# Experts' gate and up with four column sets on four array groups and block transposes on VectorE, and an earlier first norm

## Chip, cores and metric

The kernel runs on one core of a Trainium2 chip. The metric is the device time of one launch in microseconds, as the median of several runs. A profile is one execution of its own. PE is TensorE (PEld its weight loads), DVE is VectorE, ACT ScalarE, POOL GpSimd and SP the engine that issues most loads.

## What is computed

One inference step of a decoder trunk of two layers over 320 tokens (256 of a prompt, 8 x 8 of samples), all in fp32, D_MODEL = 1024, D_FF = 2816. Each layer has a mixer of four recurrent branches, a channel mixer (a dense SwiGLU in layer 0, eight SwiGLU experts with the two best of each token in layer 1) and a gated embedding.

```python
def swiglu(x, wg, wu, wd):
    return (jax.nn.silu(x @ wg) * (x @ wu)) @ wd

def moe_swiglu(x, w_router, wg, wu, wd):
    logits = (x @ w_router).astype(F32)
    top_v, top_i = lax.top_k(logits, TOP_K)
    top_w = jax.nn.softmax(top_v, axis=-1)
    combine = jnp.einsum('blk,blke->ble', top_w, jax.nn.one_hot(top_i, N_EXPERTS, dtype=F32)).astype(x.dtype)
    y = jnp.zeros_like(x)
    for e in range(N_EXPERTS):
        y = y + combine[..., e:e + 1] * swiglu(x, wg[e], wu[e], wd[e])
    return y

def trunk(x, p, states, prm):
...
    for l in range(DEPTH):
...
        mix, new = mixer_block(rmsnorm(h, prm['g_mix'][l]), st, wl, lb_all[l])
        h = h + mix
        u = rmsnorm(h, prm['g_ffn'][l])
...
```

## The kernel before

Every engine has a program of its own, written out by hand, and waits on semaphores; the order within an engine is the order of the code. Activations lie with channels on partitions (`h`, `u`: eight tiles of 128 x 320), weights come from HBM as slabs of up to 1 MB (128 x 2048 fp32) that SP loads in a fixed order.

**The start.** `h` comes by four loads, two from SP and two from ACT, which then loads the head of `cst` (ONES and EPS). ACT squares the eight tiles (L1485), PE sums them over the channels with ONES (L669, `norm_tile`) and, since `norm_and_raw` alternates, multiplies the first raw tile with slab 0 between the sums (L708, `raw_tile`: the projection of `h` scaled by its gain, before the norm's factor is known). Then come the root (ACT L1495), the reciprocal (DVE L1942), the products with it (L1945, L1952, L1955), and the remaining projection tiles on `u` (PE L684, `linear`, called by `proj`), two 128-channel tiles to a slab. ACT evacuates each tile (L1566, L1567); PE may begin tile i when tile i - 2 is evacuated (`proj_ev`). The convolution of the tiles is DVE's (L2017 to L2024, after the copies of the halo at L2003) and its silu ACT's (L1518), which stands in ACT's order ahead of the next evacuation. POOL issues eight small loads of the layer (L571 to L578: `wsm`, `sconv` and six states, 2.8 MB) after the reciprocal, then clears rows in HBM (L554, 4.6 MB). DVE waits for all eight (`layer_in`, L1996) ahead of the halo, and PE ahead of the small gate projection (L821), in which four column groups of the array take four channel tiles at a time.

**The experts.** In layer 1 each expert handles 96 tokens (`CAP`) in one turn, three token sets of 32 (`TW`). Its weights are 35 slabs (`N_X`): in three stages of 4 x 256, 4 x 256 and 4 x 192 columns four column sets of gate and four of up (a slab each), and eleven slabs of down. Ten slots hold slabs (`RX`: five of `ring`, five in `mix`); `slot_plan` orders them by `released`, and SP (L507) loads slab n into the slot that is free first, waiting on `slab_done` (`x_free`).

PE works on 128 x 32 pieces of the array: the moving operand is a slab's columns, the stationary one 32 tokens of `xg`, and the four column groups of the array write four groups of 32 PSUM partitions. `half_round` is 8 channel tiles k of four matmuls each: three token sets on the column set `wa` (L1296) and one token set on the fourth column set `wb` (L1297). A round is a half round of gate and one of up; three rounds make a stage, nine (`RND`) an expert. ACT takes the silu of gate (L1798), DVE multiplies with up (L2555, `product`), and PE turns the 128 x 256 result by two transposes into `PJ` (L1305, L1307, `hid_turn`), after the gate half of the next round. ACT copies the turned blocks to `hidT` (L1807 to L1814, `take_hid`). `down` (L1327, L1328) takes 22 blocks of `hidT` as stationary operands against three times 256 columns, and ACT copies the results (L1823, L1824). Ahead of it PE turns the rows of the next expert (`turn_in`, L1260), which POOL has loaded; POOL stores an expert's rows after `take_y` (L633). In the last expert PE also turns back the rows that were combined (`turn_back`, L1273), between half rounds.

```python
for k in range(KT):
    for t in range(3):
        mmul(out[TW * t:TW * t + TW, :], xg[:, k, TW * t:TW * t + TW], wa[:, k, :], start=(k == 0), stop=(k == KT - 1))
    last = mmul(out[3 * TW:, :], xg[:, k, TW * a:TW * a + TW], wb[:, k, :], start=(k == 0), stop=(k == KT - 1))
```

## Time and profile before

| | us |
|---|---|
| median of 3 runs (lowest to highest) | 2111.53 (2110.81 to 2112.23) |
| the profiled execution, its own time | 2109.59 |
| its span, first to last instruction | 2107.4 |
| PE busy in the span | 2049.3 |
| DVE busy in the span | 719.9 |
| ACT busy in the span | 407.7 |

The span has 52493 instructions. An fp32 matmul appears as two records, one for each pass. Records of matmuls overlap, so the pace of PE is the distance from one start to the next, not a record's length. PEclk in a window is TensorE's granted clock as a share of the higher of its two levels (1.2 and 2.4 GHz).

### The profile page before, as it was taken

The page shows a single profiled execution, that of the slowest core. Times are in us where ns is not written, and L with a number is a line of the kernel's source. Part 1 is how long each engine was busy: PE and PEld are TensorE (multiplying, and loading weights), DVE is VectorE, ACT ScalarE, POOL GpSimd, SP SyncE. Part 2 cuts the span into 40 slices and gives each one's busy share as a digit, 9 for nine tenths or more (in the row PEclk, how much of TensorE's full clock was granted, in tenths as well). Part 3 has the DMA queues.
Part 4 walks back from the last instruction along what each step waited for, and adds up shares of the span by engine and source line. Part 5 has one row for each costly group of instructions (what it writes and reads, how often), then busy time and mean ns, then how long its engine had stood idle before and what let it go on. Part 6 is the DMA issues. An engine that isn't in the chain of part 4 may idle for free.

```text
span 2107.4 us, 52493 instructions
## 1 busy us (share of the span) xinstructions
PE 2049.3 (97%) x24075; PEld 1485.1 (70%) x24075; DVE 719.9 (34%) x1555; ACT 407.7 (19%) x860; POOL 77.9 (4%) x112
## 2 busy tenths in 40 slices
PE   6999999999999999999999999999999999999987
PEld 4777667767999986777667766666666865666655
DVE  4353454444776555453454433000000000000214
ACT  2411442211000013212542112101101110111112
POOL 1000000000000001000000001000000000000101
PEclk9999999999999999999999999999999999999998
DMA  8222222233333434222122234999999999999960
GB/s 346 101 69 84 83 93 81 82 140 120 140 139 135 148 140 165 92 81 95 63 92 94 96 126 183 411 411 387 383 394 368 413 374 412 375 385 406 390 252 26
DMA packets 68131, 441.09 MB, mean 209 GB/s; under 512 B 8160, under 2 KB 10464, under 8 KB 24000
## 3 DMA queue, kind: packets, MB, share of 16 engines
q1 hardware_dynamic: 59936, 408.58, 50.0%
q0 software_dynamic: 7280, 28.36, 3.6%
q8 instruction: 192, 3.15, 0.6%
q10 hardware_dynamic: 688, 0.72, 0.1%
q14 instruction: 35, 0.29, 0.0%
HBM read 419.96 MB, written 17.67 MB: 208 GB/s over the span
## 4 chain that ended last, share of the span: by engine, by line
PE 94%; DVE 2%; issue 1%; ACT 1%; DMA 1%; POOL 0%; SPq 0%; DVEq 0%; ACTq 0%; POOLq 0%
PE PJ L684 30%; PE Q L1296 18%; PE Q L1208 7%; PE Q L1327 7%; PE PJ L1208 5%; PE Q L1328 4%; PE Q L1297 4%; PE PJ L809 3%; PE Q L695 3%; PE Q L708 1%; PE Q L690 1%; PE PJ L1305 1%; PE Q L972 1%; PE Q L987 1%; PE Q L788 1%
## 5 line engine op out<-in xcount | busy, mean ns | idle before, releaser
L684 PE MATMUL PJ<-u,ring 128*128 128x320 f32 x2112 | 601.8, 439 | 13.8 <-ACT mix L1567 9.3
L684 PEld LDWEIGHTS PJ<-u,ring 128*128 128x128 f32 x2112 | 398.4, 192 | 183.8 <-issue 21.8
L1296 PE MATMUL Q<-ring,mix 128*32 128x256 f32 (+1 forms) x4224 | 290.8, 361 | 0.9 <-ACT mix L1792 0.9
L1297 PE MATMUL Q<-mix 128*32 128x256 f32 (+1 forms) x1344 | 281.3, 363 | 0.0
L2555 DVE TENSOR_TENSOR mix<-mix,Q 128x256 f32<-128x256 f32 (+1 forms) x72 | 28.7, 399 | 666.7 <-PE Q L1297 660.4
L1296 PEld LDWEIGHTS Q<-ring,mix 128*32 128x32 f32 x4224 | 174.0, 110 | 69.6 <-issue 6.7
L1297 PE MATMUL Q<-ring,mix 128*32 128x256 f32 (+1 forms) x960 | 197.8, 361 | 0.0
L1296 PE MATMUL Q<-mix 128*32 128x256 f32 (+1 forms) x2688 | 190.0, 363 | 0.2 <-issue 0.2
L1297 PEld LDWEIGHTS Q<-mix 128*32 128x32 f32 x1344 | 143.2, 110 | 8.9 <-issue 0.5
L1296 PEld LDWEIGHTS Q<-mix 128*32 128x32 f32 x2688 | 107.1, 110 | 56.2 <-issue 5.3
L1327 PE MATMUL Q<-mix 128*32 128x256 f32 x1728 | 130.6, 379 | 0.6 <-issue 0.6
L1328 PE MATMUL Q<-mix 128*32 128x256 f32 x576 | 129.1, 379 | 0.0
L1297 PEld LDWEIGHTS Q<-ring,mix 128*32 128x32 f32 x960 | 104.4, 110 | 10.3
L1327 PE MATMUL Q<-ring,mix 128*32 128x256 f32 x1440 | 107.3, 379 | 0.0
L1328 PE MATMUL Q<-ring,mix 128*32 128x256 f32 x480 | 106.5, 379 | 0.0
L1798 ACT ACTIVATE mix<-Q 128x256 f32<-128x256 f32 (+1 forms) x72 | 26.3, 366 | 402.5 <-PE Q L1297 402.5
L1327 PEld LDWEIGHTS Q<-mix 128*32 128x32 f32 x1728 | 73.3, 110 | 23.5 <-issue 2.6
L809 PE MATMUL PJ<-BR,ring 128*128 128x320 f32 x256 | 81.8, 452 | 4.8 <-issue 3.4
L1327 PEld LDWEIGHTS Q<-ring,mix 128*32 128x32 f32 x1440 | 64.2, 110 | 24.9
L1328 PEld LDWEIGHTS Q<-mix 128*32 128x32 f32 x576 | 62.2, 109 | 23.0
L1599 ACT ACTIVATE mix<-PJ 128x320 f32<-128x320 f32 x76 | 33.2, 437 | 224.1 <-PE PJ L684 210.1
L684 PE MATMUL PJ<-mix,ring 128*128 128x320 f32 x256 | 69.8, 434 | 2.3 <-DVE mix L2058 2.3
(499 smaller groups left out, 2612.3 us busy)
## 6 DMA issues: line engine op xcount, KB each, us to landing
ring<-in_slabs_dram SPq DMA_DIRECT2D x122, 1024.0 KB, 4.8
ring<-in_xslabs_dram SPq DMA_DIRECT2D x110, 1024.0 KB, 10.4
mix<-in_xslabs_dram SPq DMA_DIRECT2D x106, 1024.0 KB, 10.6
ring<-in_xslabs_dram SPq DMA_DIRECT2D x38, 768.0 KB, 8.7
mix<-in_xslabs_dram SPq DMA_DIRECT2D x26, 768.0 KB, 8.0
xrows<-BR POOLq DMA_DIRECT2D x3, 896.0 KB, 17.4
stg<-xrows POOLq DMA_DIRECT2D x7, 384.0 KB, 11.5
yrows<-mix POOLq DMA_DIRECT2D x7, 384.0 KB, 7.9
```

Source lines behind the costliest of these rows:

```text
L684: last = mmul(out, w[:, k, j * 128:(j + 1) * 128], rhs[:, k, :], start=(k == 0), stop=(k == KT - 1))
L690: last = mmul(out[LN[i], q, tk(b)], src[LN[i], q, tk(b)], ID[LN[i], LN[i]], start=True, stop=True)
L695: last = mmul(out[LN[i], q, tk(b)], lhs[LN[i], q, tk(b)], rhs[LN[i], q, tk(b)], start=True, stop=True)
L809: last = mmul(PJ[:, prod_bank(i), 0:T], w[:, k_, t * 128:(t + 1) * 128], x[:, k_, :], start=(k_ == 0), stop=(k_ == 1))
L1208: last = mmul(out, lhs(j), rhs[:, j, :], start=(opens and first and j == 0), stop=(closes and end and j == j1 - j0 - 1))
L1296: mmul(out[TW * t:TW * t + TW, :], xg[:, k, TW * t:TW * t + TW], wa[:, k, :], start=(k == 0), stop=(k == KT - 1))
L1297: last = mmul(out[3 * TW:, :], xg[:, k, TW * a:TW * a + TW], wb[:, k, :], start=(k == 0), stop=(k == KT - 1))
L1327: mmul(Y[q][TW * t:TW * t + TW, :], hidT[:, f, TW * t:TW * t + TW], w[:, r, cols], start=first, stop=end)
L1328: last = mmul(Y[q][3 * TW:, :], hidT[:, f, TW * q:TW * q + TW], w[:, r, 768:1024], start=first, stop=end)
L1599: av(sg(m), PJ[:, i % 2 if i >= 32 else 0, 0:T], ACT.Sigmoid).then_inc(gat_act, 1)
L1798: av(sgx[:, bank, 0:w], (Q0, Q1)[bank][:, 0, 0:w], ACT.Silu).then_inc(x["silu"], 1)
L2555: v.tensor_tensor(hidr[:, bank, 0:w], sgx[:, bank, 0:w], (Q0, Q1)[bank][:, 1, 0:w], ALU.mult).then_inc(x["hid"], 1)
```

## The change

**Gate and up.** `group` replaces `half_round`: the four column groups of the array take the same 32 tokens (set g) and four different column sets, each from its own slab. Three passes over the token sets do gate for the stage, three more up. Gate's results lie in three PSUM banks (`GATE`), up's in three others (`UP`). A group needs four slabs, and a stage's four gate slabs come free together, as do its four up slabs.

**The turn.** The result of a group has 32 tokens of a column set in each group of 32 partitions. DVE multiplies as before and then transposes in blocks of 32 x 32 straight into `hidT`; `hid_turn` on PE and `take_hid` on ACT are gone. The rows of down's weights are put in the order that follows from it (`ff_rows`, on the host, as the columns are).

**The start.** DVE sets ONES and EPS by memset, ACT loads its table with a square of one column ahead, PE runs 12 matmuls of 128 columns on ONES, and `norm_and_raw` does all eight sums before the raw tiles. POOL issues the layer's loads when slab 0 is there. `gates_in` and `halo_in` are semaphores of their own for `wsm` and `sconv`; the states are waited for at their first use by PE. The clearing of rows waits for DVE's first DeltaNet normalisation (`rn`).

```diff
 def gate_done(r):
-    return 8 * (r // 3) + (1, 3, 6)[r % 3]
+    return 8 * (r // 3) + (1, 2, 4)[r % 3]
 
 
 def up_done(r):
-    return 8 * (r // 3) + (2, 4, 8)[r % 3]
+    return 8 * (r // 3) + 4 + (1, 2, 4)[r % 3]
 
 
 def released(i):
@@ -72,8 +72,7 @@
     s, j = divmod(i, 8)
     if s >= len(WID):
         return i + 1
-    r = 3 * s + (2 if j < 2 else j // 2 - 1)
-    return up_done(r) if j % 2 else gate_done(r)
+    return 8 * s + (4 if j < 4 else 8)
...
+        GATE = [Q0[:, 0, :], Q0[:, 1, :], Q1[:, 0, :]]
+        UP = [Q1[:, 1, :], PJ[:, 0, :], PJ[:, 1, :]]
+        YB = [Q2[:, 0, 0:256], Q2[:, 1, 0:256], Q1[:, 0, 0:256]]
...
                 else:
-                    pool.wait_ge(*norm_dve.at(0, "rstd"))
-                pool.dma_start(wsm[:], wsm_d[l]).then_inc(layer_in, 16)
-                pool.dma_start(sconv[:], st_conv[l]).then_inc(layer_in, 16)
+                    pool.wait_ge(slab_in[0], 16)
+                pool.dma_start(wsm[:], wsm_d[l]).then_inc(gates_in, 16)
+                pool.dma_start(sconv[:], st_conv[l]).then_inc(halo_in, 16)
...
+                if l == 0:
+                    pool.wait_ge(clear_set, 1)
+                    pool.wait_ge(*gd_dve.at(l, "rn"))
+                    clear_rows(xrows, CAP, NE * CAP)
+                    clear_rows(yrows, (NE - 1) * CAP, ROWS)
...
             def norm_and_raw(k, n, i0):
 
+                if k == 0:
+                    for i in range(KT):
+                        norm_tile(k, i)
+                    take(n)
+                    raw_tile(k, n, 0, 0, KT)
+                    raw_tile(k, n, 1, 0, KT)
+                    return
...
+                    pe.wait_ge(ones_set, 1)
+                    for i in range(N_WARM):
+                        mmul(Q2[:, 0, 0:128], ONES, ONES, start=True, stop=True)
...
-                pe.wait_ge(layer_in, PER_L_IN * (l + 1))
+                pe.wait_ge(gates_in, 16 * (l + 1))
...
-                def half_round(x, e, c0, r, up, bank):
-
-                    s, a = divmod(r, 3)
+                def group(x, e, c0, r, up):
+
+                    s, g = divmod(r, 3)
                     w = WID[s]
-                    wb = ready(x, e, c0, 8 * s + up)[:, 0:8 * w].rearrange("p (k c) -> p k c", k=KT)
-                    wa = ready(x, e, c0, 8 * s + 2 + 2 * a + up)[:, 0:8 * w].rearrange("p (k c) -> p k c", k=KT)
-                    out = (Q0, Q1)[bank][:, up, 0:w]
+                    if up:
+                        pe.wait_ge(x["hid"], e * RND + (c0 * RND + r - 2))
+                    else:
+                        pe.wait_ge(x["silu"], e * RND + (c0 * RND + r - 2))
+                    slabs_ = [ready(x, e, c0, 8 * s + 4 * up + q)[:, 0:8 * w].rearrange("p (k c) -> p k c", k=KT) for q in range(4)]
+                    out = (GATE, UP)[up][g]
                     for k in range(KT):
-                        for t in range(3):
-                            mmul(out[TW * t:TW * t + TW, :], xg[:, k, TW * t:TW * t + TW], wa[:, k, :], start=(k == 0), stop=(k == KT - 1))
-                        last = mmul(out[3 * TW:, :], xg[:, k, TW * a:TW * a + TW], wb[:, k, :], start=(k == 0), stop=(k == KT - 1))
-                    last.then_inc(x["slab_done"], 2 if a == 2 else 1)
-
-                def hid_turn(x, e, c0, r, bank):
-
-                    s, a = divmod(r, 3)
-                    pe.wait_ge(x["hid"], e * RND + (c0 * RND + r + 1))
-                    pe.wait_ge(x["hidt"], e * RND + (c0 * RND + r - 1))
-                    nc.tensor.transpose(PJ[:, bank, 0:128], hidr[:, bank, 0:128], ID)
-                    w = 128 if s < 2 else 64
-                    nc.tensor.transpose(PJ[0:w, bank, 128:256], hidr[:, bank, 128:128 + w], ID).then_inc(x["hidt_pe"], 1)
-
-                def down(x, e, c0, bank):
+                        for q in range(4):
+                            last = mmul(out[TW * q:TW * q + TW, 0:w], xg[:, k, TW * g:TW * g + TW], slabs_[q][:, k, :],
+                                        start=(k == 0), stop=(k == KT - 1))
+                    last.then_inc(x["slab_done"], 2 if g == 2 else 1)
...
-                        for r in range(RND):
-                            bank = (RND * e + r) % 2
-                            if r == 0:
-                                pe.wait_ge(main["xg"], e + 2)
-                            if e and r == 1:
-                                pe.wait_ge(main["yg"], e + 1)
-                            pe.wait_ge(main["hid"], e * RND + RND + r - 1)
-                            half_round(main, e, 1, r, 0, bank)
-                            if r:
-                                hid_turn(main, e, 1, r - 1, 1 - bank)
-                            if e == NE - 1:
-                                for k in BACK[r]:
-                                    turn_back(k)
-                            half_round(main, e, 1, r, 1, bank)
+                        pe.wait_ge(main["xg"], e + 2)
+                        for s in range(len(WID)):
+                            for r in range(3 * s, 3 * s + 3):
+                                if e and r == 2:
+                                    pe.wait_ge(main["yg"], e + 1)
+                                group(main, e, 1, r, 0)
+                            for r in range(3 * s, 3 * s + 3):
+                                if e == NE - 1:
+                                    for k in BACK[r]:
+                                        turn_back(k)
+                                group(main, e, 1, r, 1)
...
                     act.wait_ge(warm_set, 1)
+                    av(warm[:, :], warm[:, :], ACT.Square)
...
+            v.memset(ONES, 1.0).then_inc(ones_set, 1)
             v.memset(warm[:, :], 1.0).then_inc(warm_set, 1)
+            v.memset(EPSC[:, 0:1], EPS)
+            v.memset(EPSC[:, 1:2], 64 * EPS).then_inc(ones_set, 1)
...
-                dve.wait_ge(layer_in, PER_L_IN * (l + 1))
+                dve.wait_ge(halo_in, 16 * (l + 1))
...
-                def product(x, e, c0, r, bank):
-                    w = WID[r // 3]
+                def product(x, e, c0, r):
+                    s, g = divmod(r, 3)
+                    w = WID[s]
                     dve.wait_ge(x["silu"], e * RND + (c0 * RND + r + 1))
                     dve.wait_ge(x["slab_done"], e * N_X + (c0 * N_X + up_done(r)))
-                    dve.wait_ge(x["hidt_pe"], e * RND + (c0 * RND + r - 1))
-                    v.tensor_tensor(hidr[:, bank, 0:w], sgx[:, bank, 0:w], (Q0, Q1)[bank][:, 1, 0:w], ALU.mult).then_inc(x["hid"], 1)
+                    v.tensor_tensor(hidr[:, r % 2, 0:w], sgx[:, g, 0:w], UP[g][:, 0:w], ALU.mult).then_inc(x["prod"], 1)
+                    dve.wait_ge(x["prod"], e * RND + (c0 * RND + r + 1))
+                    v.transpose(hidT[:, 8 * s:8 * s + w // TW, TW * g:TW * g + TW],
+                                hidr[:, r % 2, 0:w].rearrange("p (b c) -> p b c", c=TW)).then_inc(x["hid"], 1)
 
...
 def ff_columns():
 
+    at = 0
     out = []
-    for s in range(2):
-        at = [1024 * s + 256 * a for a in range(4)]
-        out += [np.arange(c, c + 256) for c in (at[3], at[0], at[1], at[2])]
-    for a in (3, 0, 1, 2):
-        out.append(np.concatenate([np.arange(2048 + 128 * a, 2176 + 128 * a), np.arange(2560 + 64 * a, 2624 + 64 * a)]))
+    for w in WID:
+        out.append([np.arange(at + w * q, at + w * q + w) for q in range(4)])
+        at += 4 * w
     return out
+
+
+def ff_rows():
+
+    return np.concatenate([np.concatenate([c[TW * b:TW * b + TW] for c in cols]) for cols in ff_columns()
+                           for b in range(len(cols[0]) // TW)])
```

At the start PE's order is this before, from its first instruction (`mix` holds the squares, `u` the scaled `h`, `ring` the slab):

```order
L669 MATMUL Q<-mix,cst 128x320 [waits ones_in,norm_act,slab_in0]
L669 MATMUL Q<-mix,cst 128x320 [waits norm_act]
L708 MATMUL Q<-u,ring 128x320 [waits scaled]
L669 MATMUL Q<-mix,cst 128x320 [waits norm_act]
...
L708 MATMUL Q<-u,ring 128x320 [waits scaled] x10
L684 MATMUL PJ<-u,ring 128x320 [waits norm_dve,proj_ev,slab_in1]
```

and now:

```order
L741 MATMUL Q<-cst 128x128 [waits ones_set]
L741 MATMUL Q<-cst 128x128 x11
L672 MATMUL Q<-mix,cst 128x320 [waits norm_act] x8
L711 MATMUL Q<-u,ring 128x320 [waits scaled,slab_in0]
L711 MATMUL Q<-u,ring 128x320 [waits scaled] x15
L687 MATMUL PJ<-u,ring 128x320 [waits norm_dve,proj_ev,slab_in1]
```

The eight sums (L669, now L672) stand ahead of the sixteen raw matmuls (L708, now L711), and the wait for slab 0 has moved from the first sum to the first raw matmul.

In the experts PE comes before from the end of the second gate half, over the turn, to the first up half (`PJ` takes the turned blocks, `Q` the results; the slots are in `ring` and `mix`):

```order
L1296 MATMUL Q<-ring,mix 32x256 x3
L1297 MATMUL Q<-ring,mix 32x256
L1305 MATMUL PJ<-cst,mix 128x128 [waits x_hidt,x_hid]
L1307 MATMUL PJ<-cst,mix 128x128
L1296 MATMUL Q<-mix 32x256 [waits x_slab_in5,x_slab_in1]
L1296 MATMUL Q<-mix 32x256 x2
L1297 MATMUL Q<-ring,mix 32x256
```

and now over the first stage's gate groups into its first up group:

```order
L1312 MATMUL Q<-ring,mix 32x256 [waits x_slab_in1,x_slab_in2,x_slab_in0,x_slab_in3,x_silu,x_xg]
L1312 MATMUL Q<-ring,mix 32x256 x31
L1312 MATMUL Q<-ring,mix 32x256 [waits x_slab_in2,x_slab_in1,x_slab_in3,x_slab_in0,x_silu]
L1312 MATMUL Q<-ring,mix 32x256 x31
...
L1312 MATMUL Q<-ring,mix 32x256 [waits x_slab_in6,x_slab_in5,x_slab_in7,x_slab_in4,x_hid]
```

No transpose is left between the groups, and each group waits for four slabs where a half round waited for two.

## Rows read from the trace of the kernel before

**Rows 1.** The page, engines' busy time with shares, and shares of the chain that ended last.

```profile
PE 2049.3 (97%) x24075; PEld 1485.1 (70%) x24075; DVE 719.9 (34%) x1555; ACT 407.7 (19%) x860; POOL 77.9 (4%) x112
PE 94%; DVE 2%; issue 1%; ACT 1%; DMA 1%; POOL 0%; SPq 0%; DVEq 0%; ACTq 0%; POOLq 0%
```

**Rows 2.** Windows in the experts: length, each engine's busy time, PEclk, DMA share, GB/s.

```profile
1320.00:1400.00 80.00, 80.00 (x1516) 51.75 (x1512) 3.17 (x8) 9.75 (x36) 0.81 (x2) 1.00 1.02 414
1430.00:1440.00 10.00, 10.00 (x179) 6.12 (x182) 0.42 (x1) 1.35 (x6) 0.00 (x0) 1.00 0.82 295
1440.00:1450.00 10.00, 10.00 (x228) 7.38 (x220) 0.78 (x2) 1.25 (x5) 0.00 (x0) 1.00 0.96 368
1560.00:1570.00 10.00, 10.00 (x192) 5.49 (x184) 0.00 (x0) 0.00 (x0) 0.00 (x0) 1.00 1.02 422
```

**Rows 3.** Waits of the DMA queue SP over the span: total, times, longest (us).

```profile
SPq L507 <- PE Q L1297: 426.4, 144, 8.5
```

**Rows 4.** Timeline of POOL: row stores at the start of the second and last expert.

```profile
1399.76 0.53 POOL L633 DMA_DIRECT2D yrows<-mix  x1 [71.02 <-ACT mix L1824]
1948.93 0.51 POOL L633 DMA_DIRECT2D yrows<-mix  x1 [90.28 <-ACT mix L1824]
```

**Rows 5.** Timeline of PE: a half round of 256 columns, two turns, the next half round.

```profile
1403.77 0.38 PE L1297 MATMUL Q<-mix 128*32 128x256 f32 x1
1407.02 0.38 PE L1297 MATMUL Q<-mix 128*32 128x256 f32 x1
1407.38 0.33 PE L1305 MATMUL PJ<-cst,mix 128*128 128x128 f32 x1
1407.76 0.40 PE L1297 MATMUL Q<-ring,mix 128*32 128x256 f32 x1
```

**Rows 6.** Timeline of ACT: two gates of 192 columns a round apart.

```profile
1443.79 0.33 ACT L1798 ACTIVATE mix<-Q 128x192 f32<-128x192 f32 x1 [5.79 <-PE Q L1297]
1449.52 0.33 ACT L1798 ACTIVATE mix<-Q 128x192 f32<-128x192 f32 x1 [4.94 <-PE Q L1297]
```

**Rows 7.** DMA from 1310 to 1400 us; and loads from 1264 to 1312 us (size, us to landing).

```profile
DMA packets 5763, 37.31 MB, mean 415 GB/s; under 512 B 661, under 2 KB 661, under 8 KB 2295
ring<-in_xslabs_dram SPq DMA_DIRECT2D x4, 1024.0 KB, 4.7
```

**Rows 8.** Timeline of PE: four column groups with four different moving tiles.

```profile
49.75 1.28 PE L821 MATMUL Q<-u,wsm 128*32 128x320 f32 x16
```

**Rows 9.** Groups of instructions: DVE, busy time and mean ns, idle time before.

```profile
L2555 DVE TENSOR_TENSOR mix<-mix,Q 128x256 f32<-128x256 f32 (+1 forms) x72 | 28.7, 399 | 666.7 <-PE Q L1297 660.4
L2199 DVE TENSOR_TENSOR mix<-mix,Q 128x640 f32<-128x640 f32 (+1 forms) x12 | 9.1, 755 | 0.4
```

**Rows 10.** Chain that ended last, start of the program: start, us, what.

```profile
9.90 2.50 PE Q L669 x4
14.17 0.54 PE Q L708 x2
19.59 0.54 ACT rstd L1495
26.52 12.09 DMA stmm<-in_st_mlm_dram
42.81 7.01 PE PJ L684 x16
51.03 4.50 PE PJ L684 x16
```

**Rows 11.** Timeline of ACT and PE at the start.

```profile
6.35 2.98 ACT L1485 ACTIVATE mix<-h 128x320 f32<-128x320 f32 x8
24.77 5.55 PE L684 MATMUL PJ<-u,ring 128*128 128x320 f32 x20
```

**Rows 12.** Waits up to 60 us: engine, line, waited for, total, times, longest.

```profile
PE PJ L684 <- ACT mix L1567: 9.3, 1, 9.3
```

**Rows 13.** Window of the first tile after the wait: the same columns as rows 2.

```profile
42.80:49.80 7.00, 6.99 (x20) 4.41 (x24) 5.93 (x21) 1.33 (x4) 0.00 (x0) 0.64 0.97 402
```

More of the change, by code:

```diff
@@ L1326, in down @@
                                 for t in range(3):
-                                    mmul(Y[q][TW * t:TW * t + TW, :], hidT[:, f, TW * t:TW * t + TW], w[:, r, cols], start=first, stop=end)
-                                last = mmul(Y[q][3 * TW:, :], hidT[:, f, TW * q:TW * q + TW], w[:, r, 768:1024], start=first, stop=end)
+                                    mmul(YB[q][TW * t:TW * t + TW, :], hidT[:, f, TW * t:TW * t + TW], w[:, r, cols], start=first, stop=end)
+                                last = mmul(YB[q][3 * TW:, :], hidT[:, f, TW * q:TW * q + TW], w[:, r, 768:1024], start=first, stop=end)
                         last.then_inc(x["slab_done"], 1)
@@ L2927 @@
             for e in range(NE):
-                for cols in ff_columns():
+                for four in ff_columns():
                     for part in ("w_ex_gate", "w_ex_up"):
-                        m = cut_columns(xslabs, m, w[part][0, e], cols)
+                        for cols in four:
+                            m = cut_columns(xslabs, m, w[part][0, e], cols)
+                down = w["w_ex_down"][0, e][ff_rows()]
                 for c in range(FT // 2):
-                    m = cut_rows(xslabs, m, w["w_ex_down"][0, e][c * 256:(c + 1) * 256])
+                    m = cut_rows(xslabs, m, down[c * 256:(c + 1) * 256])
         n = cut(slabs, n, w["w_ple_gate"][l])
```

122 lines of the change are left out of this document (45 added, 77 removed).

## The prediction

> **What bounds the kernel now.** I read the page first, for the shares of the engines and of the chain that ended last: PE is busy 97% of the span and carries 94% of the chain [rows 1]. So only PE time, or a gap in it, is worth anything. The change touches two stretches: the experts (from about 1306 to 2043 us) and the first 50 us.
>
> In the experts the windows show PE without a gap (80.00 of 80.00 us), and the DMA engines almost as full: a share of 1.02 at 414 GB/s from 1320 to 1400, later falls to 295 and 368 GB/s and returns to 422 [rows 2]. The falls are slots: the loads waited 426 us in 144 pieces for PE to finish with a slab [rows 3]. PE sets the pace and DMA is close behind it. The pace is 91.5 us for an expert: the six row stores between 1399.76 and 1948.93 are (1948.93 - 1399.76) / 6 apart [rows 4].
>
> At the start the chain shows three things in order: PE starts at 9.90 us with the squares' sums cold, these alternate with the first raw tile so that the root comes at 19.59, and then 12.09 us pass until the last of eight small loads lands [rows 10]. PE's wait of 9.3 us is the outcome [rows 12].
>
> **The change, part by part: the experts.** An fp32 matmul is two passes. The passes of a half round of 256 columns start (1407.02 - 1403.77) / 15 = 0.217 us apart, so its 16 take 3.47 us [rows 5]. A half round of 192 columns takes 2.60 (a round of 5.73, less the turns of 0.52, halved [rows 6]). A pass holds four matmuls, one on each column group, and after the change it still does: 9 rounds x 2 x 8 x 2 passes, of the same widths. Gate and up thus keep 12 x 3.47 + 6 x 2.60 = 57.2 us, and down keeps 132 x 0.217 = 28.6.
>
> What goes is the turn on PE: between the last pass before it and the first after it lie 0.74 us in place of 0.217 [rows 5], so a turn costs 0.52 us. There are nine in an expert: 4.7 us, and 37.6 in eight. 57.2 + 28.6 + 4.7 is 90.5; the last microsecond of the 91.5 is the turning of the next expert's rows, which stays. PE alone would then need 91.5 - 4.7 = 86.8 us.
>
> Will four different moving tiles run at the pace of three equal ones and one other? The small gate projection at L821 says so: its eight matmuls (16 passes of 320 columns) read eight different tiles of `u` on four column groups and take 1.28 us, end included [rows 8]; at 0.27 us for four at once, half of the chain's 0.54 for two passes of that width [rows 10], that is four times 0.27 and a tail. One after another they would take 4.3. I cost it at nothing; nothing excludes a loss, and that one is a rival below.
>
> The turning moves to VectorE. No row shows its block transpose. Bounds: nothing, and 0.76 us, its nearest long instruction of 640 columns [rows 9]; I take 0.4, what the product of 256 columns takes. Either end is covered: DVE does one product and one transpose per 3.47 us, and has idled 667 us before 72 products [rows 9]. Who waits for it: the up group three passes on (10.4 us later) and down, whose first 16 blocks were turned a stage before and whose last six have 16 x 6 x 0.217 = 20.8 us. ScalarE loses its copies of the turned blocks, off the path. If the cover were gone the transpose would cost up to 0.76 per round, 6.8 per expert.
>
> **What is late next: the loads.** Gate needs four slabs at once and frees four at once. Slab n takes the slot of slab n - 10, so follow the worst place. When the second stage's up ends, its four slots go to loads 22 to 25. From there PE needs 6 x 2.60 + 1.0 + 28.6 = 45.2 us to the next expert's first gate, which asks for slabs up to 38. The DMA has by then to bring 2 slabs of 768 KB, 15 of 1 MB and two row transfers of 384 KB: 1.6 + 15.7 + 0.8 = 18.1 MB, at 37.31 MB / 90 us = 0.415 MB/us 43.6 us, and 2.2 us more because it had just run dry (4.7 from issue to landing, less 2.5 of transfer [rows 7]). That is 45.8, so PE waits 0.6 us, and with the 0.1 MB of instructions that are fetched in that time 0.9. Elsewhere (gate and up of one stage after another) a release of four is due 10.4 us after the last and needs only two of its slabs for the next group: 4.7 + 2.5 = 7.2 us, covered. A whole expert is 35.4 MB, 85.4 us at that rate, under 86.8: the loads delay but do not bind. I take 0.9 for seven experts, 6 us; bounds 0 and, at the 387 GB/s that 35.4 MB in 91.5 us make now, all of the 37.6 (its own rival).
> The experts: -37.6 + 6 = **-31.5 us**.
>
> The Trainium skill, "DMA: Bandwidth & Descriptors", section Specifications, puts the HBM limit of one core at about 358 GB/s; by that an expert's loads would take 99 us, and the experts could gain nothing. The trace decides against it for this run: 414 and 422 GB/s [rows 2].
>
> **The start.** ONES and EPS come from a memset, the load of `cst`'s head goes, ScalarE's table is loaded ahead of the first square, and all sums come before the raw tiles. The squares took 2.98 us from 6.35 [rows 11]; without the 1.28 of the table load ahead of them they begin at about 5.1 and PE's sums at 5.5. Cold, four passes take 2.50; then two take 0.54 [rows 10]: 2.50 + 6 x 0.54 = 5.7, so sums end at 11.2. The 12 warming matmuls may remove the 1.4 us of cold; I cost them at nothing and keep the 1.4 for the range. Raw tiles: 16 x 0.54 = 8.6, to 19.8, in place of 24.77 [rows 11]. Slab 0 landed at 9.9, no hindrance. The reciprocal on DVE stands behind memsets and ends before 17, so `u` is ready when PE asks.
>
> Then the 9.3 us. The convolution waits for its halo alone, and the loads of POOL start when slab 0 lands, not at 22.6. The chain is DVE to ScalarE to PE: tile 2's evacuation stands behind the first silu on ScalarE. DVE is free at about 21 and needs 3.1 us for halo and first tile (38.73 to 41.8 before), so silu and evacuation end by 25.2; PE asks at 19.8 + 8.8 = 28.6. What may be late is `cst` (1.7 MB), which DVE awaits as well: the 2.8 MB of POOL now travel beside it. At 10 us 3.8 MB of SP's are open; all 6.6 MB at 0.415 end at 26, and the evacuation then at 30.1: 1.5 us of wait at most. PE comes to the fourth tile warm: it now takes 7.01 us at a granted clock of 0.64, the next 4.50 at the full one [rows 10, 13]. So PE ends three tiles at 19.8 + 8.8 + 4.5 = 33.1, against 49.82: **-16.7**, less 0.7 for `cst`: -16. Bounds: -18.1 (warm sums) and -9 (the gap goes, the rest is lost to later loads). Clearing rows (4.6 MB) moves behind the first DeltaNet normalisation, where the DMAs have room and slabs are four ahead; POOL's stores behind it are not awaited. Layer 1's two new semaphores replace a wait that cost nothing there.
>
> **Sum.** 2109.6 (the profiled run: span 2107.4) - 31.5 - 16 = 2062.1. The median of the runs is 1.9 above the profiled one: **2064.0 us**.
>
> **Rivals.**
> *The loads bind.* Between 86.8 us of PE and 85.4 of loads there are 1.4 us of room; bursts of four, row stores and skew between the engines could keep the mean at some 395 GB/s, 89.6 us for an expert: 8 x 2.8 = 22 us of the gain are then lost, 2086, and at 387 GB/s all of it, 2095. For it: with the share still at 0.96 one window moved only 368 GB/s [rows 2]. Against it: 80 us on end at 414. The skill's 358 belongs here and would leave nothing either. Chance 0.15; PE would show waits for `slab_in` at each expert's first gate.
> *The start gains only its gap.* Loads of POOL and SP meet, `cst` or a slab comes late, and -9 stands: 2071. Chance 0.12.
> *Slower: the moving tiles do not share.* Now three groups of four read one slab; if reads of different slabs took turns at a port, each pass would lengthen. There are 2304 passes of gate and up; to eat 47.5 us each must lengthen by 0.021 us (10%), and at a third more (0.29 us) the kernel would take 2231. Against: L821 [rows 8]. Chance 0.03.
> *The turn is only moved:* PE waits for VectorE's product and transpose in place of turning, so the start alone is gained: 2095. Against it stand 667 us of idling [rows 9]. Chance 0.02.
>
> **Numbers.** The likeliest case has 0.68 and a range of its own from 2057 (no waits for loads, warm sums) to 2075. Eight in ten: 2054 to 2084, which takes in the start's rival and half of the loads'. The low end adds to 2057 what a shorter start than reckoned could bring. A measurement of this kernel can tell about 0.2% (4 us) from no change. Only the slower rival and accidents reach that: faster 0.95, same 0.02, slower 0.03.
>
> **What would show it.** PE's first L687 tile at about 20 us and the router-like matmuls (L834) at 33 in place of 49.8; granted clock near 1 there. Row stores 87.5 to 88 us apart; passes still 0.217 apart in both gate and up; no turns on PE; DVE transposes under 0.8 us with idling before them; DMA share near 1 throughout, PE waiting under 1 us per expert for slabs. Passes of 0.24 us and more, or waits of 3 us per expert, would make the prediction wrong.

## The result, and the profile after

| | before | after |
|---|---|---|
| median of five runs, us | 2110.81 (2110.17 to 2112.23) | 2100.87 (2099.14 to 2101.44) |
| span of the profiled run, us | 2107.4 | 2099.4 |
| first expert's first gate product to the last output copy of the last expert, us | 737.4 | 744.8 |

The ratio is 0.9952, with a 95% interval from 0.9938 to 0.9965: 10 us faster, where 47 were forecast and 2054 was the low, 2084 the high end. The start did what was forecast. The experts, which were to give 31.5 us, took 7.4 more. The first seven of them, from the first gate product to the start of the last row store, took 643.2 us (1292.11 to 1935.31), as before (643.1, 1305.87 to 1948.93): there the removed work gained nothing. The whole of the 7.4 us was lost in the eighth, 101.6 us after 94.3.

The page of the changed kernel, for [rows 1]: the engines' busy time, then the shares of the chain. PE is still 97% busy, but of the chain 7% is now DMA, where it was 1%.

```profile
PE 2029.3 (97%) x23955; PEld 1542.6 (73%) x23955; DVE 750.5 (36%) x1630; ACT 371.8 (18%) x669; POOL 77.9 (4%) x112
PE 88%; DMA 7%; DVE 2%; issue 1%; ACT 1%; POOL 0%; SPq 0%; DVEq 0%; ACTq 0%; POOLq 0%
```

The chain at the start, for [rows 10] (start, us, what). It has no gap, and the three tiles ahead of the small gates (L687, 18.82) take 12.92 together, 4.3 each; the last of them is the one that took 7.01 and stood behind the 9.3 us of wait. The tile behind the gates (32.96) takes 4.50, as before. The small gates stand at 31.74; they were at 49.82, so the start gave 18.1 us.

```profile
1.08 4.80 PE Q L741 x24
5.89 4.32 PE Q L672 x16
10.21 8.61 PE Q L711 x32
18.82 12.92 PE PJ L687 x48
31.74 1.21 PE Q L834 x16
32.96 4.50 PE PJ L687 x16
```

The experts. First the two parts that were asked to show whether the products and the turns behave: PE's timeline (start, us, operation) and DVE's groups. The passes of four different moving tiles start 0.22 us apart, as before [rows 5]. A block transpose takes 0.445 us at 256 columns, between the two bounds, and its engine idles.

```profile
1402.66 0.38 PE L1312 MATMUL PJ<-mix 128*32 128x256 f32 x1
1402.88 0.38 PE L1312 MATMUL PJ<-mix 128*32 128x256 f32 x1
1403.09 0.38 PE L1312 MATMUL PJ<-mix 128*32 128x256 f32 x1
```

```profile
L2533 DVE STREAM_TRANSPOSE mix<-mix 128x256 f32<-128x256 f32 x42 | 18.7, 445 | 1.4
L2531 DVE TENSOR_TENSOR mix<-mix,PJ 128x256 f32<-128x256 f32 x28 | 11.8, 421 | 72.2 <-PE PJ L1312 72.2
```

Then PE's waits from 1290 to 2000 us (total, times, longest). In the trace before PE had no wait for a slab in this stretch. Now there are 18, with 26.3 us in all, and 5.4 us in gaps for which the profile shows no releaser. Twelve of the 18 stand at the first stage's up or at the second stage's gate, shortly behind the stretch in which down's slots are loaded again; only two (0.67 and 1.24 us) stand at an expert's first gate, the place that the prediction had worked out.

```profile
PE Q L1312 <- DMA ring<-in_xslabs_dram: 13.8, 9, 4.4
PE Q L1312 <- DMA mix<-in_xslabs_dram: 12.5, 9, 2.3
PE PJ L1312 <- issue: 3.0, 3, 1.5
PE Q L1312 <- issue: 2.4, 2, 1.3
```

One of them in the chain: the first stage's gate of the second expert frees four slots at 1393.8, and four loads are issued into them. Ahead of them in the queue are still three loads of 1 MB, issued from 1377.96 to 1383.14 into slots of down, which land at 1395.2, 1398.5 and 1401.0. The second stage's gate needs only the first two of the four, as the prediction said; the second of these lands at 1406.99, 12.8 us after its issue. PE, which is done with up before that, waits 1.26 (the last row is its timeline's).

```profile
1384.88 8.93 PE Q L1312 x164
1393.80 0.02 issue
1393.82 0.33 SPq L512
1394.15 0.04 issue
1394.19 12.79 DMA mix<-in_xslabs_dram
1406.99 0.14 issue
1407.12 12.95 PE Q L1312 x233
```

```profile
1407.12 0.41 PE L1312 MATMUL Q<-ring,mix 128*32 128x256 f32 x2 [1.26 <-DMA mix<-in_xslabs_dram]
```

The DMA issues (size, median us to landing) say that a full queue is the rule and no accident. Of the three rows the first is from the page of the changed kernel, the second from the page before, and the third from the same stretch before (1264 to 1312 us) from which [rows 7] has its 4.7. So 4.7 us was the time of four loads into an empty queue, and the kernel before showed 10.4 us under load already.

```profile
ring<-in_xslabs_dram SPq DMA_DIRECT2D x108, 1024.0 KB, 13.3
ring<-in_xslabs_dram SPq DMA_DIRECT2D x110, 1024.0 KB, 10.4
mix<-in_xslabs_dram SPq DMA_DIRECT2D x5, 1024.0 KB, 14.6
```

Last the windows, for [rows 2]; and two more, of 5 us, behind that wait. From 1320 to 1400 PE is busy for 77.06 of 80 us and the DMA moves 395 GB/s, not 414. Some 8 us after the end of PE's wait the DMA engines have no free slot to load into (0.78 at 282 GB/s): both run dry by turns.

```profile
1320.00:1400.00 80.00, 77.06 (x1492) 63.36 (x1488) 5.67 (x14) 5.99 (x15) 1.03 (x2) 1.00 0.98 395
...
1440.00:1450.00 10.00, 9.15 (x190) 7.09 (x185) 2.04 (x6) 0.81 (x1) 0.00 (x0) 1.00 1.01 421
```

```profile
1405.00:1410.00 5.00, 3.74 (x72) 2.48 (x68) 0.86 (x2) 0.00 (x0) 0.00 (x0) 1.00 1.01 415
1410.00:1415.00 5.00, 5.00 (x100) 4.20 (x96) 0.00 (x0) 0.77 (x2) 0.00 (x0) 1.00 1.00 417
1415.00:1420.00 5.00, 5.00 (x100) 3.94 (x96) 0.00 (x0) 0.38 (x1) 0.00 (x0) 1.00 0.78 282
```

The row stores, for [rows 4], are (1935.31 - 1385.77) / 6 = 91.6 us apart: the pace of an expert is the old one of 91.5.

```profile
1385.77 0.53 POOL L638 DMA_DIRECT2D yrows<-mix  x1 [72.57 <-ACT mix L1807]
...
1935.31 0.51 POOL L638 DMA_DIRECT2D yrows<-mix  x1 [90.28 <-ACT mix L1807]
```

### The profile page after: what moved, and what is told of

Read it like the earlier page. It is cut to its first block, busy times and chain, and to the rows that moved or that the text cites. A ratio compares the mean times of both kernels' runs of the same rounds, so it can differ in the third digit from the quotient of the medians.

```text
span 2099.4 us, 52207 instructions
## 1 busy us (share of the span) xinstructions
PE 2029.3 (97%) x23955; PEld 1542.6 (73%) x23955; DVE 750.5 (36%) x1630; ACT 371.8 (18%) x669; POOL 77.9 (4%) x112
## 4 chain that ended last, share of the span: by engine, by line
PE 88%; DMA 7%; DVE 2%; issue 1%; ACT 1%; POOL 0%; SPq 0%; DVEq 0%; ACTq 0%; POOLq 0%
PE PJ L687 30%; PE Q L1312 11%; PE Q L1221 7%; PE PJ L1312 6%; PE Q L1334 6%; PE PJ L1221 5%; PE Q L1335 5%; DMA mix<-in_xslabs_dram 4%; DMA ring<-in_xslabs_dram 3%; PE PJ L822 3%; PE Q L698 3%; PE Q L711 2%; PE Q L693 1%; PE Q L985 1%; PE Q L801 1%
## 5 line engine op out<-in xcount | busy, mean ns | idle before, releaser
L687 PE MATMUL PJ<-u,ring 128*128 128x320 f32 x2112 | 599.2, 437 | 4.5 <-ACT mix L1599 4.4
L687 PEld LDWEIGHTS PJ<-u,ring 128*128 128x128 f32 x2112 | 396.0, 191 | 174.4 <-issue 10.3
L1312 PE MATMUL Q<-mix 128*32 128x256 f32 (+1 forms) x3072 | 235.0, 368 | 15.0 <-DMA ring<-in_xslabs_dram 12.8
L1312 PE MATMUL Q<-ring,mix 128*32 128x256 f32 (+1 forms) x3072 | 234.5, 366 | 14.8 <-DMA mix<-in_xslabs_dram 10.4
L1312 PEld LDWEIGHTS Q<-mix 128*32 128x32 f32 x3072 | 157.1, 111 | 50.5 <-issue 22.1
L1312 PEld LDWEIGHTS Q<-ring,mix 128*32 128x32 f32 x3072 | 154.3, 111 | 48.2 <-issue 20.5
L1312 PE MATMUL PJ<-ring,mix 128*32 128x256 f32 (+1 forms) x1536 | 136.1, 361 | 2.2 <-issue 2.2
L1312 PE MATMUL PJ<-mix 128*32 128x256 f32 (+1 forms) x1536 | 136.5, 361 | 0.8 <-issue 0.8
L1334 PE MATMUL Q<-mix 128*32 128x256 f32 x1584 | 116.7, 379 | 0.0
L1335 PE MATMUL Q<-mix 128*32 128x256 f32 x528 | 116.3, 378 | 0.0
L1312 PEld LDWEIGHTS PJ<-ring,mix 128*32 128x32 f32 x1536 | 85.4, 110 | 18.1 <-issue 2.9
L1312 PEld LDWEIGHTS PJ<-mix 128*32 128x32 f32 x1536 | 89.3, 109 | 11.8 <-issue 1.1
L1799 ACT ACTIVATE mix<-Q 128x256 f32<-128x256 f32 (+1 forms) x72 | 26.3, 366 | 391.0 <-PE Q L1312 391.0
L1334 PEld LDWEIGHTS Q<-ring,mix 128*32 128x32 f32 x1584 | 66.0, 110 | 19.7
L1334 PEld LDWEIGHTS Q<-mix 128*32 128x32 f32 x1584 | 65.8, 109 | 18.3
L822 PEld LDWEIGHTS PJ<-BR,ring 128*128 128x128 f32 x256 | 47.2, 196 | 36.1 <-issue 19.2
L1335 PEld LDWEIGHTS Q<-mix 128*32 128x32 f32 x528 | 57.1, 109 | 21.3
## 6 DMA issues: line engine op xcount, KB each, us to landing
ring<-in_xslabs_dram SPq DMA_DIRECT2D x108, 1024.0 KB, 13.3
```

What stands on the lines that cost most here:

```text
L687: last = mmul(out, w[:, k, j * 128:(j + 1) * 128], rhs[:, k, :], start=(k == 0), stop=(k == KT - 1))
L822: last = mmul(PJ[:, prod_bank(i), 0:T], w[:, k_, t * 128:(t + 1) * 128], x[:, k_, :], start=(k_ == 0), stop=(k_ == 1))
L1312: last = mmul(out[TW * q:TW * q + TW, 0:w], xg[:, k, TW * g:TW * g + TW], slabs_[q][:, k, :], start=(k == 0), stop=(k == KT - 1))
L1334: mmul(YB[q][TW * t:TW * t + TW, :], hidT[:, f, TW * t:TW * t + TW], w[:, r, cols], start=first, stop=end)
L1335: last = mmul(YB[q][3 * TW:, :], hidT[:, f, TW * q:TW * q + TW], w[:, r, 768:1024], start=first, stop=end)
L1799: av(sgx[:, g, 0:w], GATE[g][:, 0:w], ACT.Silu).then_inc(x["silu"], 1)
```

## The experiments

The theory after the first profile: in each group of products PE needs four slabs **at once**, and gives four back at once, out of ten. The loads then have 10.4 us (7.8 in the narrow stage) for a burst that stands behind other loads, and the turns that were taken from PE became waits for slabs. Its rivals: the bytes themselves bind, at some 390 GB/s; or four moving tiles, or the clock, make PE slow. Each ratio is to the kernel before, run on the same chip as the variant. Its median was 2109.4 to 2112.2 us in the four groups of runs, so times of different groups can differ by some 3 us that may be the chip's; where that matters the difference by the ratios is given too (the changed kernel's is 0.9952).

**1, 2. The two parts alone.** `start_only` takes from the diff the memsets, the warming products, `norm_and_raw` for the first norm, the two semaphores and POOL's order; `experts_only` takes the rest.

> The kernel before with only the start of the change (warming multiplies, the first norm before the first product, the small weights on semaphores of their own, the clears later); experts as before. Every theory: the start gives 18 us, some 3 us of it go at the lower clock in the SSD branch near 340 us as in the change, so 2096 (2092 to 2098). If it gave the whole 18 us, the loss near 340 us is not a matter of the shifted order; if under 12 us, then part of what I read as the start's gain came from the experts' end of the program. The experts' stage stays at 737 us.

> The changed kernel with the start of the kernel before, so only the experts' part of the change. By the first two runs of this study the start alone is worth 17 us, so this is slower than before by what the experts lose: +7 us, 2118 (2115 to 2122). If the two parts interact (the earlier start makes the experts' loads collide), it is near 2110 instead.

Measured: `start_only` 2092.57, ratio 0.9915 (0.9894 to 0.9937), that is 16.9 us faster; `experts_only` 2118.37, ratio 1.0044 (1.0027 to 1.0060), 8.8 us slower. Both times are as expected. The parts add up (-16.9 + 8.8 = -8.1, against -9.9 measured) to within the scatter, so no interaction shows. The start was worth its forecast of 16; the experts' part is a loss by itself.

**3. Half the bytes.** From the eleventh slab on, only the first half of a slab's columns is loaded; PE's products are the same in number and read stale weights for the rest.

```
-                    sp.dma_start(xslot(X_SLOT[n])[:, 0:xwide(i)], xsrc(e, i))...
+                    cut = xwide(i) if n < RX else xwide(i) // 2
+                    sp.dma_start(xslot(X_SLOT[n])[:, 0:cut], xsrc(e, i)[:, 0:cut])...
```

> The changed kernel, but each expert slab after the first ten is loaded only in its first half of columns, so the products use stale weights for the rest (it leaves half the loading out; TensorE's work is the same). Loads theory: PE never waits, the pitch of an expert falls from 92 to 87 us, the clock drops behind the waits go with them, the time is 2060 (2055 to 2066). Rival, the four array groups or the clock are what is slow: within 5 us of 2101.

Measured: 2076.17 (2072.25 to 2083.20), ratio 0.9850 (0.9823 to 0.9877). So PE's own work fits into less: 25 us came with the loads alone, and the theory that PE is slow by itself falls. But it was to be 2060 (2055 to 2066), and that was missed. PE's waits from 1290 to 2000 us show what is left: little for slabs, and gaps in which nothing that the profile shows is waited for, 9.8 us in all.

```profile
PE PJ L1313 <- issue: 5.1, 3, 2.4
PE Q L1313 <- DMA mix<-in_xslabs_dram: 3.4, 2, 2.9
PE Q L1313 <- issue: 2.6, 3, 1.3
PE Q L1336 <- issue: 2.1, 3, 1.2
```

**4, 5. One slab at a time, with the same bytes.** A slab is cut the other way: two of the eight row tiles for all four column groups, instead of eight row tiles for one group. `k_need` changes the need alone; `k_slabs` gives two of the four back half way through the last pass as well (the last two lines of the edit).

```
-                    slabs_ = [ready(x, e, c0, 8 * s + 4 * up + q)... for q in range(4)]
                     for k in range(KT):
+                        if k % 2 == 0:
+                            pair = ready(x, e, c0, 8 * s + 4 * up + k // 2)...rearrange("p (k q c) -> p k q c", k=2, q=4)
                         for q in range(4):
-                            last = mmul(..., slabs_[q][:, k, :], ...)
+                            last = mmul(..., pair[:, k % 2, q, :], ...)
+                        if g == 2 and k == 3:
+                            last.then_inc(x["slab_done"], 1)
```

> The changed kernel with the same bytes per slab and the same ten slots, but a slab holds two of the eight row tiles for all four column groups, so that a group's first pass needs one slab at a time, and two slabs are released half way through its last pass instead of four at its end. Theory of the four (a release of four and a need of four with ten slots leave the loads too little time): the waits at the stages' starts shrink from 5.7 us an expert to under 3, time 2072 (2062 to 2085). Rival, the DMA engines' bandwidth is the bound whatever the order of need: 2098 to 2101.

> Slabs of two row tiles for all four groups with ten slots, but all four of a group are released at the end of its last pass, as in the changed kernel: only the staggered need is left of that edit. Both halves of the theory counted alike: 2086 (2079 to 2093), about half of the 27 us. If only the release matters: 2098 to 2101; if only the need: 2074.

Measured: `k_slabs` 2074.34, ratio 0.9831 (0.9802 to 0.9860); `k_need` 2076.18, ratio 0.9841 (0.9825 to 0.9858). The bandwidth rival falls: the same 35.4 MB an expert come sooner. PE's waits for slabs from 1290 to 2000 us fall with the time, from 26.3 us to 9.6 in `k_need` (the two rows) and 7.2 in `k_slabs`. And the theory was half wrong in its detail: I had counted need and release alike, 2086 for `k_need`, and the need is 25 of the 27 us (23 of 26 by the ratios); what the release adds, 2 us, is within the intervals.

```profile
PE Q L1313 <- DMA mix<-in_xslabs_dram: 7.6, 6, 3.2
PE Q L1313 <- DMA ring<-in_xslabs_dram: 2.0, 3, 0.9
```

The size fits the trace: the changed kernel's 18 waits have a mean of 26.3 / 18 = 1.5 us, and a first pass of tokens that reads slab after slab comes to the last of the four 3 slabs x 2 tiles x 2 passes x 0.217 = 2.6 us after the first.

**6, 7. A slot more, a slot less**, in the changed kernel, four slabs at once as there. The eleventh lies in `BR`.

```
-RX, RO = 10, 7
+RX, RO = 11, 7         (slots9: 9, 7)
```

> The changed kernel with eleven slots instead of ten for the expert slabs (the eleventh lies in the branch outputs' buffer, which nobody uses in this stage); four slabs are still needed and released at once. Theory of the slots: each load may start one slab earlier, 2.5 us of DMA time, at each of the stages' starts: 2086 (2078 to 2094). Rival, the bytes bind: 2098 to 2101.

> The changed kernel with nine slots. Theory of the slots: the reverse of eleven, 10 to 25 us slower, 2116 (2108 to 2126). Rival, the bytes bind or the array groups: 2101 to 2104.

Measured: nine 2127.19, ratio 1.0070 (1.0046 to 1.0094); ten 2100.87; eleven 2082.72, ratio 0.9858 (0.9841 to 0.9876). Eleven is as expected, nine a little above its range (2126). With nine slots the changed kernel is slower than the one before. By the ratios a slot less costs 25 us and a slot more gives 20. PE's waits for slabs from 1290 to 2000 us go the same way: 48.6 us with nine slots, 26.3 with ten, 14.1 with eleven. The same window, 1400 to 1580 us, of the profiles of nine and of eleven slots (length, PE, PEld, DVE, ACT, POOL, PEclk, DMA share, GB/s): fewer slots, less PE, fewer bytes, and a lower clock.

```profile
1400.00:1580.00 180.00, 169.59 (x3184) 124.48 (x3178) 14.79 (x36) 11.59 (x29) 2.00 (x4) 0.97 0.94 371
```

```profile
1400.00:1580.00 180.00, 175.43 (x3389) 139.07 (x3385) 14.78 (x36) 12.75 (x32) 2.00 (x4) 1.00 0.99 400
```

**8, 9. Both, and a release one by one.** `k_slabs11` is `k_slabs` with eleven slots; in `k_each11` each slab is given back by itself as the last pass has read it.

> Slabs of two row tiles for all four groups and eleven slots together. If what is left of the waits there (about 1 us an expert, and 9 us in the last one with its row gathers) is again a matter of the lead of the loads: 2069 (2064 to 2073). If it is something else, the same as with ten slots, 2072 to 2076.

> As the kernel with two-tile slabs and eleven slots, and each of a group's four slabs is released as its last pass has read it, one by one instead of two by two. What is left of slab waits there is some 0.8 us an expert: 2068 (2064 to 2071). If those are not a matter of the release: 2071, no change.

Measured: 2071.45, ratio 0.9804 (0.9787 to 0.9821), and 2071.35, ratio 0.9818 (0.9802 to 0.9835). The eleventh slot adds about 3 us (6 by the ratios), near what the intervals can tell, and the finer release nothing that can be told. `k_slabs11` lies in the range of its first expectation (2064 to 2073) and half a microsecond below that of the second, so it does not decide between them; for `k_each11` it is the second, no change. `k_slabs11` is the best version of this study, 40 us below the kernel before and 29 below the changed one. Its row stores are (1908.47 - 1380.39) / 6 = 88.0 us apart, and its window from 1400 to 1580 shows DMA engines that no longer run dry. Its page has 16.8 us in the median from a slab's issue to its landing, more than the 13.3 of the changed kernel, and yet its waits for slabs are 6.9 us and not 26.3: a long time in the queue does no harm by itself, since the loads are issued that much earlier before their need.

```profile
1380.39 0.54 POOL L642 DMA_DIRECT2D yrows<-mix  x1 [68.90 <-ACT mix L1814]
...
1908.47 0.51 POOL L642 DMA_DIRECT2D yrows<-mix  x1 [86.67 <-ACT mix L1814]
```

```profile
1400.00:1580.00 180.00, 177.72 (x3440) 137.68 (x3436) 14.79 (x36) 13.17 (x33) 2.01 (x4) 1.00 1.01 408
```

**10, 11. The turns put back on PE**, with unused results, ahead of each up group: in the changed kernel and in `k_slabs11`.

```
+                    if up:
+                        for i in range(2):
+                            nc.tensor.transpose(out[:, 256 + 128 * i:384 + 128 * i], ...ID..., ID)
```

> The changed kernel with two 128-column transposes added on PE ahead of each of the nine products with up (results unused), as many as the kernel before had: 0.52 us x 72 = 37 us of PE work back. If the loads set the pace of the experts, the added work fills PE's waits: 2101 to 2112. Rival, PE's own work sets it and the removed turns were worth their whole time: 2135 to 2139.

> The kernel with two-tile slabs and eleven slots, with the same added transposes (72 times two, 0.52 us each pair, results unused) that cost the changed kernel only 8 us. If TensorE sets the pace of the experts once the loads keep up: +28 to +37 us, 2104 (2099 to 2108). If the loads still set it: under +15, below 2087.

Measured: 2109.40, ratio 1.0004 (0.9992 to 1.0016), and 2091.69, ratio 0.9914 (0.9890 to 0.9938): +8.5 and +20.2 us against the kernels without the added turns (+11 and +23 by the ratios). As much work of PE, 37 us, costs 8.5 where PE waits for slabs, as expected, and 20 where the loads nearly keep up. My 28 to 37 for the second was too high. Its trace says why: with the turns PE has no wait left for a slab at all, and the experts' first gates are 91.1 us apart to within 0.1. That is the pure pace of PE's work with turns; less 9 x 0.5 us it is 86.6 without, the 86.8 of the forecast. `k_slabs11` itself runs at 88.0, and the last expert's wait below is filled too. So part of the added work went into waits there as well.

**12. The last expert's row gathers**, left out of `k_slabs11` (the experts' results are then not gathered, stale rows are combined).

> The kernel with two-tile slabs and eleven slots, without the six indirect loads of chosen expert rows (it leaves out the gathering of the experts' results, so that stale rows are combined). In that kernel TensorE waits some 9 us more in the last expert than in the others, just after those loads. If they cause it: 2064 (2061 to 2067). If the last expert's waits have another cause (the last slabs behind the ring's release): 2070 to 2072.

Measured: 2062.31, ratio 0.9766 (0.9748 to 0.9784), 9.1 us less (8 by the ratios): expected was 7. In `k_slabs11` POOL issues six gathers from 1916.40 on, 2.6 MB that go into the DMA queues beside the slabs. A window behind them shows PE waiting for slabs, and the granted clock falls with the wait:

```profile
1916.40 1.00 POOL L649 DMA_INDIRECT sts<-yrows,place  x1 [7.42 <-DMA yrows<-mix]
...
1922.71 0.91 POOL L649 DMA_INDIRECT sth<-yrows,place  x1 [0.30 <-issue]
```

```profile
1940.00:1950.00 10.00, 6.47 (x68) 2.79 (x72) 0.87 (x2) 0.00 (x0) 0.00 (x0) 0.66 1.00 378
```

An estimate of where the time goes: at the 415 GB/s of [rows 7] 2.6 MB take 6.3 us of the DMA engines.

The changed kernel has the same gathers, issued from 1944.39 on, and behind them its longest wait: 4.4 us at 1974.15, for a slab that took 18.3 us from issue to landing. In its last expert, from the row store on, PE waits 6.9 us for slabs (0.20 + 2.28 + 4.40), and the lower clock in the windows from 1950 to 1980 takes 3.4 more: 10.3 of the 12 us by which this expert missed its forecast of 4.7 less. How much of that is the gathers' was not measured in the changed kernel itself. Before, with the same gathers, there was no wait for a slab here.

**13, 14. The gaps without a releaser.** They stand mostly in the stage of 192 columns, which came last. Its order is changed to `WID = (192, 256, 256)`, with the transpose's blocks and down's wait moved along.

> The kernel with half of each slab loaded, its stages in the order 192, 256, 256 columns instead of 256, 256, 192. With half the loads TensorE still idled 1 to 2.4 us once in most experts, in the stage of 192 columns, with no releaser in the trace. If these gaps come from the narrow passes (more instructions in the same time than the engine gets), they move to the first stage; if they come from what stands near down and the next expert's rows, they stay in the last stage. Time about the same, 2071 to 2078.

> The kernel with two-tile slabs and eleven slots, its stages in the order 192, 256, 256 columns. With half the loads this order gave 8 us. If that is worth the same here: 2064 (2061 to 2068); if the stage of 192 columns at an expert's start, behind down, meets the busiest stretch of the DMA engines instead (its four slabs last 7.8 us of TensorE's time, not 10.4): no gain or slower, 2071 to 2080.

Measured: 2067.98, ratio 0.9808 (0.9792 to 0.9825), and 2071.52, ratio 0.9812 (0.9795 to 0.9828). With half the loads it gave 8 us, more than expected, and the gaps fell from 9.8 to 3.9 us, but they did not move to the first stage: the three of 0.9 us and more are in products of 256 columns of the second. In the kernel with all its loads it gave nothing, the time of the second expectation but not its reason. PE's waits from 1290 to 2000 us of `k_narrow11`:

```profile
PE PJ L1317 <- issue: 8.0, 7, 1.9
PE Q L1317 <- DMA ring<-in_xslabs_dram: 2.4, 3, 1.3
PE Q L1317 <- issue: 2.0, 4, 0.9
1486.22 0.53 PE L1317 MATMUL PJ<-BR,mix 128*32 128x192 f32 x8 [1.88 <-issue]
```

The waits for slabs fell from 6.9 us in `k_slabs11` to 2.4, and the gaps without a releaser rose from 4.0 to 10.0; 7.4 of these stand in products of 192 columns, now the first stage (the last row is the longest). So here the gaps did go with the narrow products, and what the order gained in slabs it lost in gaps. What the engine lacks in them is open. PE's waits in `pe_turns11`, where it has more to do, list none.

**15. No warming products** (`N_WARM = 0`).

> The changed kernel without its twelve warming products of ones, everything else kept. In the changed kernel the first norm's sums of squares ran at the full clock; without them they and part of the first product run at the lower level, as that stretch did before (0.64): 3 to 5 us longer, 2105 (2103 to 2107). If the warming is worth nothing, since TensorE waits for the first slab anyhow: 2101.

Measured: 2101.55 (2099.20 to 2105.98), ratio 0.9951 (0.9933 to 0.9969), against 2100.87 with them. Its trace has 6.48 us for the norm's sums, which take 4.32 in the changed kernel, and the small gates come 2.0 us later there. That the sums run at the lower clock is argued from their pace; the granted clock that the profile gives for 5 to 12 us is 1.00.

```profile
5.76 6.48 PE L672 MATMUL Q<-mix,cst 128*128 128x320 f32 x16 [5.76 <-ACT mix L1484]
```

So they are worth 2.0 us at the start, less than the 3 to 5 expected, and too little to be told from the scatter of the whole: the median is that of the other expectation, 2101. The traces also show where 3.4 us of the start's 18.1 went in the profiled run of the change: PE fell to the lower clock near 340 us and again near 360, in a stretch of small products (two windows of the changed kernel; the granted clock is 0.66 in both).

```profile
339.00:344.00 5.00, 5.00 (x22) 3.91 (x21) 0.65 (x2) 1.02 (x1) 0.00 (x0) 0.66 0.00 0
359.00:364.00 5.00, 5.00 (x19) 3.52 (x20) 4.70 (x8) 1.18 (x3) 0.00 (x0) 0.66 0.00 0
```

From one store of POOL to the next (L586) it took 51.90 us, in `no_warm` 50.07, in `start_only` 48.52 and before 48.52. Nothing of that stretch was changed. `no_warm` has the first of the two falls, and `start_only`, with the same start as the changed kernel, has neither: they come and go from one profile to another, and why is open.

## Why the prediction was wrong

- **What bounds it.** Right as far as PE goes, and right that the DMA engines are close behind. But a busy PE at 97% was read as if all its work were worth its time; `pe_turns` shows 37 us of it worth 8.5.
- **Four moving tiles at the old pace.** Right: passes 0.22 us apart.
- **The turn hidden on VectorE.** Right: 0.445 us, estimated 0.4. PE waits for no product or transpose in the trace.
- **86.8 us of PE's work for an expert.** Right: 91.1 less 4.5 in `pe_turns11`.
- **What is late next: the loads.** This is the step that failed. I looked for the worst place and took it to be the one where 17 loads must come in 45 us; everywhere else I said that "a release of four is due 10.4 us after the last and needs only two of its slabs for the next group: 4.7 + 2.5 = 7.2 us, covered". That took the queue to be empty at each release. It was not: at a DMA share of 1.0 the loads of down's slots stand ahead, and a slab of 1 MB took 13.3 us from issue to landing in the median, not 4.7. The 4.7 was read from four loads at the stage's start; the page before had 10.4 us for the same loads. The result was 26.3 us of waits where I had 6, twelve of the 18 behind the first stage's gate or up, and 5.4 us of gaps. At the experts' first gates, where the 6 us were to be, there were 1.9. The prediction's own sign of being wrong, waits of 3 us per expert, came: 26.3 / 8 = 3.3. The windows in which the clock fell behind a wait (0.83 from 1670 to 1680, 1860 to 1870 and 1970 to 1980, 0.87 from 1950 to 1960, 0.96 from 1960 to 1970) took (3 x 0.17 + 0.13 + 0.04) x 10 = 6.8 us more. That makes 38.5, less the 6 foreseen 32.5, of the 38.9 missing (31.5 forecast, 7.4 lost); 6 us are not accounted for, most of them in the first seven experts, and the cause of the gaps is open. That the waits are the cause is shown by the edits: the staggered need alone brings back 25 us, the eleventh slot alone 18, and the waits shrink with both.
- **The rival "the loads bind"** had 0.15, with 2086 to 2095 for 395 to 387 GB/s. Its outcome is nearest: 395 GB/s in the window that had 414, though the time lies 6 us above its 2095. Its mechanism was a mean rate that the DMA engines could not pass. That is refuted by 408 GB/s in `k_slabs11` with the same bytes: the rate is low since they wait for slots, and they wait since PE waited. The Trainium skill, "DMA: Bandwidth & Descriptors", section Bandwidth, Measured, gives 425 GB/s for a transfer of 16 MB with the pair's other core idle, and about 358 for each core with both streaming. The windows of 417 to 421 here, with one core at work, agree with the first.
- **The start.** Right in size: -16 forecast, -16.9 by `start_only`, -18.1 in the chain at 32 us, which is the forecast's bound for warm sums. `cst` cost no wait, for which 0.7 had been taken.
- **The other rivals** (tiles that do not share, a turn that is only moved, a start that gains only its gap) did not come.

The range failed with the same step: it took in half of the loads' rival, and neither it nor the rival allowed that the experts could lose more than PE's whole gain, which the last one did.

## What to carry to other kernels

When work is taken off an engine that is 97% busy, ask for the cover that it gave to the next resource, here 5 us an expert for loads that took 93% of PE's time (85.4 of 91.5 us). Work out when a load lands from the queue as it stands at its release, not from one load alone (4.7 us); the page of the kernel before has the time under load in its DMA issues (10.4 us here). That time alone does not say that loads are late (it is longer still in the best version): compare the landing with the need. And where several buffers are needed together, cut the data so that the first pass takes them one after another: with the same bytes and the same buffers that was worth 25 us here.

## What the runs showed of the hardware that was not expected

For a part of the time in which row gathers are open, the DMA engines are as busy as ever and move a third less: in `k_slabs11`, from 1915 to 1950 us in 40 slices, 269 to 337 GB/s for some 7 us where the neighbours have 420. The gathers are issued from 1916.40 to 1922.71 and land 10 to 21 us later, so the fall comes at their end and not over their whole time. In `no_gather11` their wait is gone, but their rate alone was not measured.

```profile
DMA  9999999999999999999999999999999999999999
GB/s 440 431 403 403 421 421 426 407 421 393 412 435 393 426 435 407 431 389 435 384 417 440 377 428 321 288 290 281 269 297 304 337 360 438 407 407 421 428 414 400
```

A long wait of PE was often followed by a lower granted clock (0.66 in the window from 1940 to 1950 of `k_slabs11`, 0.83 in three of the changed kernel), so that a wait cost more than its length. In the changed kernel this was so after all four waits of more than 2 us in the experts, in `half_load` after neither of two idle times of that length (2.4 and 2.9 us). And one and the same stretch of small products ran at the lower clock in one profile and at the full one in another: 3.4 us, with no edit to that stretch.
